# The high-part product of 512 columns, issued as two of 256 columns with the same weights

## The chip, the cores and the metric

The kernel runs on 1 core of one Trainium2 chip. The metric is the device time of one execution of the program in microseconds (us); a kernel's time is the median over its runs. Before the change it is 2643.83 us, the median of 3 runs (2641.62 to 2645.67).

## What is computed

Two transformer blocks, one after the other, on 256 tokens of 2048 features, in float32. The first has 16 heads of windowed attention and 16 of attention with a forget gate, then a gated feed-forward part with a short causal convolution. The second has twelve heads of dilated window attention and eight of block-sparse attention, two gates, and a feed-forward part with a squared ReLU. Almost all of the arithmetic is in the products with the large weight matrices:

```python
proj = h @ w_in[l]                       # 2048 x 4368
mix = jnp.concatenate([o_a, o_b], axis=-1) @ w_out[l]
u = causal_dwconv(h @ w_up[l], conv_w[l], conv_b[l])
y = (jax.nn.gelu(gate, approximate=True) * val) @ w_down[l]
...
proj = h @ w_in                          # 2048 x 11776
ya = ya.transpose(0, 2, 1, 3).reshape(Bsz, S, A_OUT) @ w_branch_a
yb = yb.transpose(0, 2, 1, 3).reshape(Bsz, S, B_WIDTH) @ w_branch_b
x = x + mixed @ w_out
x = x + jnp.square(jax.nn.relu(h2 @ w_up)) @ w_down
```

## The kernel before, in words

**Stages and tiles.** All activations lie transposed, features on the 128 partitions and the 256 tokens (`T`) along the free dimension. A weight matrix is cut into blocks of 128 x 128. `make_stages` (L171) lists the stages in order: `pre` and `in1` (projections of the first block), `out1`, then `up1_c` and `dn1_c` in three chunks (feed-forward of the first block), `in2` (projections of the second block), `mix2` (gates and branches), `out2`, and `up2_c` and `dn2_c` in four chunks. A stage is a loop of `iters` passes; a pass has `units` units of up to 16 blocks, and gives `nm` output tiles, each the sum over its blocks (`mtiles`: mostly 16; 14 in two of the `dn1` chunks; 8 in `out1`; 16, 16, 4 and 8 in `mix2`). Without `in2` there are 411 such tiles with 5936 blocks: 3 in `pre`, 32 in `in1`, 32 in `out1`, 88 in `up1`, 48 in `dn1`, 64 in `mix2`, 16 in `out2`, 64 in `up2`, 64 in `dn2`.

**High and low parts.** Float32 products are made of reduced-precision ones. ScalarE rounds each weight to its high part (`whi`, L996), VectorE takes the rest (`wlo` = raw - `whi`, L1271). An activation tile `hS` or `aS` holds its high part in columns 0 to 255 and its low part in columns 256 to 511. For each block two products are made (L740 and L741, and L677 and L678 in the wide start):

```python
one = mm(acc_bank[:, :], h_w, act, kk == 0, False)
mm(acc_bank[:, T:], l_w, act[:, 0:T], False, False)
```

The first has the high weights as the stationary operand and streams all 512 columns into one whole bank of PSUM (2 KB per partition): the high times high product in the left half, the high times low product in the right half. The second has the low weights and streams the 256 high columns, and adds into the right half. In the last block of a tile the two come in the other order (L743, L744), so that the product of 512 columns ends the tile and gives `mt_done`. Afterwards ScalarE copies one half out of the bank (L1049) and VectorE adds the other (L1341 and like lines). Banks `G0` and `G1` alternate from tile to tile; The third tile of `pre`, two tiles of each pass of `mix2` and the two wide starts (first passes of `up1_0` and `up2_0`, three tiles at once) also use `SB` banks: 272 blocks in all.

**What sets the order.** Every engine's program is written out by hand. On TensorE, `mtile` (L690) goes through the blocks of a tile; `carried` puts steps of the attention and norms between tiles and at half a tile. At the first and the middle block of a unit it waits for `lo_done`, at a tile's start for `ev_done` (the bank is free again). SyncE's queue loads raw weights into four slots ahead of that, ScalarE and VectorE split them up to three units ahead. `unit_used`, given by the first product of a unit, tells them that the slots of the unit before are free.

**`in2` is built another way** (L751 to L791): there the activations are the stationary operand and three blocks of weights, 384 columns, stream through: `x_h` with `h_w`, `x_h` with `l_w`, `x_l` with `h_w`. The first two have the same stationary operand. The change does not touch it.

All products go through the one helper `mm` (L654), so line L655 stands for nearly all of them. A call of it issues a load of the stationary operand and the product (the profile's PEld LDWEIGHTS and PE MATMUL). Transposes on TensorE have lines of their own (L844, L926).

Of the kernel before, what the change touches and what calls it, by code (L numbers as in the profile page):

```python
# [34 lines left out]
T = 256  # L35
# [172 lines left out]
def build(nc, dram, out):  # L208
# [8 lines left out]
    with ctx:  # L217
# [3 lines left out]
        def sem(name):  # L221
            return ctx.enter_context(nc.semaphore(name))
# [99 lines left out]
        mt_done = sem("mt_done")  # L322
# [76 lines left out]
        def input_of(st, p):  # L399

            on_a = st.name == "out1" or st.name[:3] in ("dn1", "up2") or (st.name == "mix2" and p >= 2)
            return aS if on_a else hS

        def is_wide(st, it):
            return st.wide and isinstance(it, int) and it == 0

        def accumulator(st, it, p):

            if st.name == "mix2" and p >= 2:
                return SB[p - 2]  # L410
            if st.name == "pre" and p == 2:
                return SB[2]
            return SB[p] if is_wide(st, it) and p in (2, 3) else G[st.bank(p)]
# [87 lines left out]
        def carried(engine, st, it, pos, step):  # L501

            if st.name in CARRIED and isinstance(it, int) and it == 0:
                source, steps = CARRIED[st.name]
                ST_NOW[engine] = source
                for name in steps.get(pos, ()):
                    step(name, ST[source].iters - 1)
                ST_NOW[engine] = st.name
# [138 lines left out]
        def w0(v):  # L647

            return not isinstance(v, int) or v > 0
# [3 lines left out]
        def _(pe):  # L653
            def mm(o, w, m, start, stop):  # L654
                return pe.matmul(o, w, m, start=start, stop=stop, skip_group_check=False)  # L655

            def wide_start(st):

                for p in range(2):
                    if st.g(0, p) > 1:  # L660

                        pe.wait_ge(ev_done, st.g(0, p) - 1)
                for kk in range(KT):

                    pe.wait_ge(h_ready, KT * FILL[st.name] + kk + 1)
                    act = input_of(st, 0)[:, kk, :]
                    for p in range(WIDE):
                        flat = st.start[p] + kk
                        k, within = flat // st.blocks, flat % st.blocks
                        slot = (st.ubase + k) % W_SLOTS  # L670
                        if within in (0, st.half):

                            pe.wait_ge(lo_done, st.piece(0, k, 0 if within == 0 else 1) + 1)
                        bank = accumulator(st, 0, p)
                        h_w, l_w = (w[:, slot, within * P:(within + 1) * P] for w in (whi, wlo))
                        if kk < KT - 1:
                            one = mm(bank[:, :], h_w, act, kk == 0, False)  # L677
                            mm(bank[:, T:], l_w, act[:, 0:T], False, False)  # L678
                            if kk == 0 and p == 0 and st.prev:

                                one.then_inc(unit_used, 1)
                        else:
                            one = mm(bank[:, T:], l_w, act[:, 0:T], False, False)
                            mm(bank[:, :], h_w, act, False, True).then_inc(mt_done, 1)
                            if p:

                                one.then_inc(unit_used, 1)

            def mtile(st, it, p, last):
                if is_wide(st, it) and p < WIDE:  # L690
                    if p == 0:
                        wide_start(st)
                        norm_sums(NORM_IN[st.name])
                    return
                carried(0, st, it, p, step)
                g = st.g(it, p)
                acc_bank = accumulator(st, it, p)
                X = input_of(st, p)
                first_block = {("out1", 1): 8, ("mix2", 3): A_SLOTS}.get((st.name, p % 2 if st.name == "out1" else p), 0)
                f = g - 1  # L700
                if st.name == "pre" and p == 2:
                    f = 0
                if st.name == "mix2":

                    f = g - 3 if not isinstance(it, int) or it else (f if p < 2 else 0)
                if w0(f) and not (is_wide(st, it) and p == WIDE):

                    pe.wait_ge(ev_done, f)
                n = st.mtiles[p]

                spreads = st.name in NORM_IN and isinstance(it, int) and it == 0 and p == (WIDE if st.wide else 2)
                for kk in range(n):
                    if kk == n // 2:
                        carried(0, st, it, p + 0.5, step)
                    if st.name == "pre" and p == 2 and kk == 8:
                        norm_sums(NORM_IN["pre"])
                    if spreads and kk == (4 if st.wide else 13):
                        norm_spread(NORM_IN[st.name])
                    flat = st.start[p] + kk
                    k, within = flat // st.blocks, flat % st.blocks  # L720
                    slot = (st.ubase + k) % W_SLOTS
                    if within in (0, st.half):

                        pe.wait_ge(lo_done, st.piece(it, k, 0 if within == 0 else 1) + 1)
                    if p == 0 and st.name in FILL and FILL[st.name] is not None:

                        pe.wait_ge(h_ready, KT * FILL[st.name] + kk + 1)
                    if st.name[:2] == "dn" and p == 0:

                        pe.wait_ge(a_ready, A_BASE["up" + st.name[2:]] + kk + 1)  # L730
                    if kk == 0 and (st.name, p) in (("mix2", 2), ("mix2", 3)):

                        pe.wait_ge(a_ready, A_BASE["in2"] + A_SLOTS + B_HEADS - (2 if p == 2 else 0))
                    if st.name == "out1" and p < 2 and kk in (0, n - 1):

                        pe.wait_ge(a_ready, 14 if kk == 0 else 15 + p)
                    act = X[:, first_block + kk, :]
                    h_w, l_w = (w[:, slot, within * P:(within + 1) * P] for w in (whi, wlo))
                    if kk < n - 1:
                        one = mm(acc_bank[:, :], h_w, act, kk == 0, False)  # L740
                        mm(acc_bank[:, T:], l_w, act[:, 0:T], False, False)  # L741
                    else:
                        one = mm(acc_bank[:, T:], l_w, act[:, 0:T], False, False)  # L743
                        end = mm(acc_bank[:, :], h_w, act, False, True)  # L744
                        end.then_inc(mt_done, 1)
                    if kk == 0 and p == WIDE if is_wide(st, it) and k < W_SLOTS else within == 0 and (st.prev or k):

                        one.then_inc(unit_used, 1)
# [44 lines left out]
            def norm_sums(n):  # L793

                src, _ = NORMS[n]
                if n == 0:

                    pe.wait_ge(const_in, 16)

                pe.wait_ge(*ACC_DONE[n])  # L800
                split_sum = n in (3, 5, 7)
                for c in range(2):
                    total = y[:, 0, c * P:(c + 1) * P] if src == "x" else acc[:, src, c * P:(c + 1) * P]
                    end = mm(SB[4 * c][:, 0:1], total, ones[:, 0:1], True, not split_sum)
                if split_sum:

                    pe.wait_ge(sqy, KT * ((n - 1) // 2))
                    for c in range(2):
                        end = mm(SB[4 * c][:, 0:1], sq2[:, c * P:(c + 1) * P], ones[:, 0:1], False, True)
                end.then_inc(nsum, 1)  # L810

            def norm_spread(n):


                pe.wait_ge(npow, n + 1)
                if n:
                    pe.wait_ge(ncopy, n)
                for c in range(2):
                    end = mm(SB[1][:, c * P:(c + 1) * P], rs[:, c:c + 1].to_broadcast([P, P]), ident, True, True)
                end.then_inc(nbc, 1)  # L820
# [1105 lines left out]
```

## Time and profile before

| | |
|---|---|
| median of 3 runs | 2643.83 us (2641.62 to 2645.67) |
| the profiled execution's own time | 2642.45 us |
| its span | 2640.7 us |
| TensorE products, busy | 2560.3 us (97%), 14612 products |
| TensorE weight loads, busy | 2248.0 us (85%), 14612 loads |
| VectorE busy | 1789.1 us (68%) |
| ScalarE busy | 1291.2 us (49%) |
| GpSimd busy | 280.0 us (11%) |
| mean granted TensorE clock | 0.991 of full |
| DMA | 461.42 MB, mean 175 GB/s |

The span is the time from the first to the last record of the execution. Products and loads of TensorE are recorded apart, because they overlap: the end of a product in the records is modelled, and a product's follower starts before that end. The start of each is recorded as it happens. A chain in order of time follows what ended last back through what released it, and so shows which engine's work made the length of each stretch.

### The profile page before, as it was taken

Reading aid. Unit: us, or ns where it says so; the run is one execution under the profiler, and the core shown is the slowest. Engines: PE = TensorE matmul, PEld = TensorE weight load, DVE = VectorE, ACT = ScalarE, POOL = GpSimd, SP = SyncE. Lnnn points to the kernel's source line nnn. Section 1 sums busy time; section 2 is a strip of 40 time slices with the busy share of each in tenths; the row PEclk is TensorE's granted clock in tenths of the full one; section 3 lists DMA queues with packets and bytes.
Section 4 is the critical chain, followed back from the end, with each engine's and each line's share of the span. In section 5 each row is a group of like instructions: output and inputs, shape, how many; then the busy total and the mean of one; then the engine's idle time right before and its main releaser. Section 6 shows DMA issues by size and latency. Waiting matters only on the chain.

```text
span 2640.7 us, 44360 instructions
## 1 busy us (share of the span) xinstructions
PE 2560.3 (97%) x14612; PEld 2248.0 (85%) x14612; DVE 1789.1 (68%) x2904; ACT 1291.2 (49%) x2374; POOL 280.0 (11%) x303
## 2 busy tenths in 40 slices
PE   7999979999999999979999999999999999999999
PEld 6888768888888888869999988887888888888888
DVE  7777779875886788675555556667766565665664
ACT  6656545434444444546555565455544444444443
POOL 1000133310330233130000000000100000000000
PEclk9999989999999999989999999999999999999999
DMA  6444435556555555525555545556555555555554
GB/s 226 147 148 137 155 128 172 187 174 197 182 179 183 191 189 184 188 93 192 171 162 173 166 133 187 188 178 203 185 177 190 185 183 189 186 186 186 184 188 137
DMA packets 163249, 461.42 MB, mean 175 GB/s; under 512 B 17962, under 2 KB 37310, under 8 KB 163134
## 3 DMA queue, kind: packets, MB, share of 16 engines
q1 hardware_dynamic: 163134, 459.91, 53.1%
q8 instruction: 69, 1.13, 0.2%
q14 instruction: 46, 0.38, 0.0%
HBM read 457.71 MB, written 2.13 MB: 174 GB/s over the span
## 4 chain that ended last, share of the span: by engine, by line
PE 85%; DVE 7%; ACT 4%; issue 2%; DMA 1%; POOL 1%; SPq 0%; POOLq 0%; DVEq 0%; ACTq 0%
PE G L655 75%; PE SB L655 8%; DVE wlo L1264 2%; DVE wlo L1271 1%; PE MB L655 1%; PE SB L844 1%; DVE sq L1582 1%; DVE x L438 1%; ACT y L1068 1%; POOL rs L1781 1%; DVE hS L1643 1%; DMA raw<-in_in 0%; ACT whi L996 0%; ACT vT L1161 0%; ACT hS L1201 0%
## 5 line engine op out<-in xcount | busy, mean ns | idle before, releaser
L655 PE MATMUL G<-hS,whi 128*128 128x512 f32 x3712 | 1312.9, 400 | 29.5 <-DVE wlo L1271 12.4
L655 PE MATMUL G<-hS,wlo 128*128 128x256 f32 x3712 | 1007.8, 282 | 0.0
L1271 DVE TENSOR_TENSOR wlo<-raw,whi 128x1024 fp32r<-128x1024 f32 (+3 forms) x790 | 904.0, 1185 | 93.9 <-ACT whi L996 78.3
L655 PEld LDWEIGHTS G<-hS,whi 128*128 128x128 f32 x3712 | 689.2, 189 | 186.1 <-DVE wlo L1271 14.3
L996 ACT ACTIVATE whi<-raw 128x1024 fp32r<-128x1024 f32 (+3 forms) x790 | 753.1, 999 | 70.5 <-DMA raw<-in_mix 27.1
L655 PEld LDWEIGHTS G<-hS,wlo 128*128 128x128 f32 x3712 | 704.0, 190 | 20.5
L655 PE MATMUL G<-aS,whi 128*128 128x512 f32 x1952 | 682.9, 399 | 2.4 <-DVE og L1341 2.2
L1049 ACT ACTIVATE tmp<-G 128x256 f32<-128x256 f32 x374 | 143.9, 385 | 952.4 <-PE G L655 951.8
L655 PE MATMUL G<-aS,wlo 128*128 128x256 f32 x1952 | 526.6, 281 | 6.9 <-DVE aS L462 4.6
L655 PEld LDWEIGHTS G<-aS,whi 128*128 128x128 f32 x1952 | 358.6, 188 | 81.6 <-DVE og L1341 3.4
L655 PEld LDWEIGHTS G<-aS,wlo 128*128 128x128 f32 x1952 | 368.7, 189 | 21.5 <-DVE aS L462 5.5
L1341 DVE TENSOR_TENSOR og<-G,tmp 128x256 f32<-128x256 f32 x144 | 61.0, 424 | 233.8 <-ACT tmp L1049 233.8
L1264 DVE TENSOR_TENSOR wlo<-raw,whi 128x512 fp32r<-128x512 f32 x240 | 151.3, 686 | 96.3 <-ACT whi L987 95.8
L655 PE MATMUL G<-whi,hS 128*128 128x384 f32 x640 | 175.2, 346 | 13.7 <-DVE hS L1643 10.8
L655 PE MATMUL SB<-whi,hS 128*128 128x384 f32 x640 | 172.4, 341 | 0.0
L987 ACT ACTIVATE whi<-raw 128x512 fp32r<-128x512 f32 x240 | 134.5, 629 | 54.7 <-PE G L655 26.1
L655 PEld LDWEIGHTS G<-whi,hS 128*128 128x128 f32 x640 | 118.7, 192 | 15.3 <-issue 6.5
L1755 POOL TENSOR_TENSOR heads<-sq,rsb 128x256 f32<-128x256 f32 x88 | 70.3, 799 | 462.0 <-DVE sq L1341 460.7
L655 PEld LDWEIGHTS SB<-whi,hS 128*128 128x128 f32 x640 | 116.2, 188 | 0.3
L655 PE MATMUL G<-wlo,hS 128*128 128x384 f32 x320 | 108.6, 340 | 0.0
L655 PE MATMUL SB<-wlo,hS 128*128 128x384 f32 x320 | 107.0, 334 | 0.0
L1352 DVE TENSOR_TENSOR heads<-G,tmp 128x256 f32<-128x256 f32 x71 | 30.1, 424 | 97.8 <-ACT tmp L1049 97.8
(168 smaller groups left out, 1885.9 us busy)
## 6 DMA issues: line engine op xcount, KB each, us to landing
raw<-in_up SPq DMA_DIRECT2D x304, 512.0 KB, 4.7
raw<-in_dn SPq DMA_DIRECT2D x160, 512.0 KB, 4.6
raw<-in_in SPq DMA_DIRECT2D x192, 256.0 KB, 3.2
raw<-in_in SPq DMA_DIRECT2D x64, 512.0 KB, 4.6
raw<-in_out SPq DMA_DIRECT2D x64, 512.0 KB, 4.9
raw<-in_dn SPq DMA_DIRECT2D x64, 448.0 KB, 3.8
raw<-in_mix SPq DMA_DIRECT2D x64, 384.0 KB, 3.1
raw<-in_mix SPq DMA_DIRECT2D x64, 320.0 KB, 3.3
```

The lines of the kernel that those rows point to most:

```text
L438: chain(eng.tensor_tensor(x[:, tiles, :], x[:, tiles, :], y[:, tiles, :], ALU.add))
L655: return pe.matmul(o, w, m, start=start, stop=stop, skip_group_check=False)
L844: end = pe.transpose(bank[:, a * P:(a + 1) * P], pr[:, a * P:(a + 1) * P], ident)
L987: act.activation(dst[:, :, part, :], raw8[:, IN2_SLOT(j), :].rearrange("p (k n) -> p k n", k=KPG), ACT.Copy).then_inc(hi_done, 1)
L996: act.activation(whi[:, slot, a * P:b * P], raw[:, h0 % RAW_SLOTS, 0:(b - a) * P], ACT.Copy).then_inc(hi_done, 1)
L1049: act.activation(tmp[:, st.bank(p), :], accumulator(st, it, p)[:, T:], ACT.Copy, scale=scale).then_inc(tmp_done, 1)
L1068: end = act.activation(probs[s][:, cols], probs[s][:, cols], ACT.Exp, bias=nm[:, m, n:n + 1], accum_out=den[:, s, n:n + 1])
L1264: dve.tensor_tensor(l_w[:, :, part, :], raw8[:, IN2_SLOT(j), :].rearrange("p (k n) -> p k n", k=KPG), h_w[:, :, part, :].bitcast(F32), ALU ...
L1271: dve.tensor_tensor(wlo[:, slot, a * P:b * P], raw[:, h0 % RAW_SLOTS, 0:(b - a) * P], whi[:, slot, a * P:b * P].bitcast(F32), ALU.subtract ...
L1341: dve.tensor_tensor(dest, A, B, ALU.add).then_inc(ev_done, 1)
L1352: dve.tensor_tensor(dest, A, B, ALU.add).then_inc(summed, 1)
L1755: pool.tensor_tensor(ub[p][:, 2:2 + T], sq[:, p % 2 * T:(p % 2 + 1) * T], rsb[:, 0, :], ALU.mult).then_inc(u_scaled, 1)
```

## The change

A helper `high` is put beside `mm`. It issues the product of the high weights whole if it is the first or the last of its tile (`start` or `stop` is set), and otherwise as two: columns 0 to 255, then columns 256 to 511, with the same weights, the same bank and the same activation tile. All four places that issued the product of 512 columns in `wide_start` and `mtile` call it. `in2`, the attention and the norms are as they were. Where a product that gives `unit_used` or `mt_done` is split, the second half gives it.

```diff
+            def high(bank, w, act, start, stop):
+
+                if start or stop:
+                    return mm(bank[:, :], w, act, start, stop)
+                mm(bank[:, 0:T], w, act[:, 0:T], False, False)
+                return mm(bank[:, T:], w, act[:, T:], False, False)
+
...
-                            one = mm(bank[:, :], h_w, act, kk == 0, False)
+                            one = high(bank, h_w, act, kk == 0, False)
                             mm(bank[:, T:], l_w, act[:, 0:T], False, False)
...
-                            mm(bank[:, :], h_w, act, False, True).then_inc(mt_done, 1)
+                            high(bank, h_w, act, False, True).then_inc(mt_done, 1)
...
-                        one = mm(acc_bank[:, :], h_w, act, kk == 0, False)
+                        one = high(acc_bank, h_w, act, kk == 0, False)
                         mm(acc_bank[:, T:], l_w, act[:, 0:T], False, False)
                     else:
                         one = mm(acc_bank[:, T:], l_w, act[:, 0:T], False, False)
-                        end = mm(acc_bank[:, :], h_w, act, False, True)
+                        end = high(acc_bank, h_w, act, False, True)
```

Lines behind the helper move down by 7 (L724 becomes L731, L1271 becomes L1278).

On TensorE, the end of one tile and the start of the next around the first transposes of `vT` (L858), near the program's start, before the change (`G` is the accumulation bank, `hS` the activations, `whi` and `wlo` the weights):

```order
L655 MATMUL G<-hS,whi 128x512
L655 MATMUL G<-hS,wlo 128x256
L655 MATMUL G<-hS,whi 128x512
L655 MATMUL G<-hS,wlo 128x256 x2
L655 MATMUL G<-hS,whi 128x512
L858 MATMUL SB<-cs,vT 128x128 [waits ev_done,rows_in_sb]
L858 MATMUL SB<-cs,vT 128x128
L655 MATMUL G<-hS,whi 128x512 [waits lo_done,ev_done]
L655 MATMUL G<-hS,wlo 128x256
L655 MATMUL G<-hS,whi 128x512
L655 MATMUL G<-hS,wlo 128x256
```

The same place with the change:

```order
L655 MATMUL G<-hS,whi 128x256 x2
L655 MATMUL G<-hS,wlo 128x256
L655 MATMUL G<-hS,whi 128x256 x2
L655 MATMUL G<-hS,wlo 128x256 x2
L655 MATMUL G<-hS,whi 128x512
L865 MATMUL SB<-cs,vT 128x128 [waits ev_done,rows_in_sb]
L865 MATMUL SB<-cs,vT 128x128
L655 MATMUL G<-hS,whi 128x512 [waits lo_done,ev_done]
L655 MATMUL G<-hS,wlo 128x256
L655 MATMUL G<-hS,whi 128x256 x2
L655 MATMUL G<-hS,wlo 128x256
```

Inside a tile all products are now of 256 columns, three to a block; the last product of a tile and the first of the next stay at 512 columns, and where nothing stands between two tiles they still follow each other. Nothing moves on the other engines.

## Rows read from the trace of the kernel before

**Rows 1.** The page: busy time of the engines, and the chain that ended last

```profile
PE 2560.3 (97%) x14612; PEld 2248.0 (85%) x14612; DVE 1789.1 (68%) x2904; ACT 1291.2 (49%) x2374; POOL 280.0 (11%) x303
...
PE 85%; DVE 7%; ACT 4%; issue 2%; DMA 1%; POOL 1%; SPq 0%; POOLq 0%; DVEq 0%; ACTq 0%
```

**Rows 2.** The chain in order of time: start us, us, what

```profile
799.57 255.46 PE G L655 x1446
...
2099.77 537.31 PE G L655 x3041
```

**Rows 3.** The page's groups: busy us, mean ns of one, idle before, releaser

```profile
L655 PE MATMUL G<-hS,whi 128*128 128x512 f32 x3712 | 1312.9, 400 | 29.5 <-DVE wlo L1271 12.4
L655 PE MATMUL G<-hS,wlo 128*128 128x256 f32 x3712 | 1007.8, 282 | 0.0
...
L655 PE MATMUL G<-aS,whi 128*128 128x512 f32 x1952 | 682.9, 399 | 2.4 <-DVE og L1341 2.2
L1049 ACT ACTIVATE tmp<-G 128x256 f32<-128x256 f32 x374 | 143.9, 385 | 952.4 <-PE G L655 951.8
...
L1341 DVE TENSOR_TENSOR og<-G,tmp 128x256 f32<-128x256 f32 x144 | 61.0, 424 | 233.8 <-ACT tmp L1049 233.8
```

**Rows 4.** Timeline of TensorE's products at a tile's end: start us, us, what

```profile
1003.14 0.28 PE L655 MATMUL G<-hS,wlo 128*128 128x256 f32 x1
1003.26 0.40 PE L655 MATMUL G<-hS,whi 128*128 128x512 f32 x1
1003.50 0.40 PE L655 MATMUL G<-hS,wlo 128*128 128x256 f32 x2
1003.74 0.63 PE L655 MATMUL G<-hS,whi 128*128 128x512 f32 x2
1004.21 0.28 PE L655 MATMUL G<-hS,wlo 128*128 128x256 f32 x1
1004.32 0.40 PE L655 MATMUL G<-hS,whi 128*128 128x512 f32 x1
```

**Rows 5.** Timeline of TensorE's weight loads in the same stretch

```profile
1003.14 0.19 PEld L655 LDWEIGHTS G<-hS,whi 128*128 128x128 f32 x1
...
1004.21 0.19 PEld L655 LDWEIGHTS G<-hS,whi 128*128 128x128 f32 x1
```

**Rows 6.** Timeline, nine transposes of 128 columns in `in2`: products, then loads

```profile
1538.46 1.20 PE L844 MATMUL SB<-cs,y 128*128 128x128 f32 x9 [0.55 <-ACT y L1075]
...
1538.46 0.96 PEld L844 LDWEIGHTS SB<-cs,y 128*128 128x128 f32 x9 [0.87 <-ACT y L1075]
```

**Rows 7.** Timeline of products at half the clock; three blocks from first to last row

```profile
1830.35 0.63 PE L655 MATMUL G<-hS,whi 128*128 128x512 f32 x1
...
1832.27 0.63 PE L655 MATMUL G<-hS,whi 128*128 128x512 f32 x1
```

**Rows 8.** That stretch: us, busy of each engine, PEclk, DMA share, GB/s

```profile
1830.06:1833.40 3.34, 3.34 (x12) 2.79 (x12) 3.31 (x6) 2.71 (x5) 1.20 (x1) 0.50 0.78 242
```

**Rows 9.** Timeline after a wait, a tile of `up2_0`; 13 blocks, first to last row

```profile
1942.00 0.40 PE L655 MATMUL G<-aS,whi 128*128 128x512 f32 x1
1942.23 0.28 PE L655 MATMUL G<-aS,wlo 128*128 128x256 f32 x1
1942.35 0.39 PE L655 MATMUL G<-aS,whi 128*128 128x512 f32 x1
...
1943.28 0.28 PE L655 MATMUL G<-aS,wlo 128*128 128x256 f32 x1
1943.39 0.39 PE L655 MATMUL G<-aS,whi 128*128 128x512 f32 x1
...
1946.51 0.39 PE L655 MATMUL G<-aS,whi 128*128 128x512 f32 x1
```

**Rows 10.** The chain in order of time, two tiles of 16 blocks in `mix2`

```profile
1595.92 11.20 PE G L655 x64
```

**Rows 11.** Timeline of products in `in2`; 12 products between the rows' starts

```profile
1539.85 0.51 PE L655 MATMUL SB<-whi,hS 128*128 128x384 f32 x2
...
1541.93 0.33 PE L655 MATMUL SB<-whi,hS 128*128 128x384 f32 x1
```

## The prediction

> **What bounds the kernel now.** I read the page's busy shares and its chain first, then the chain in order of time, then the groups of instructions, and last the starts of single products. TensorE is busy for 97% of the span and holds 85% of the chain that ended last [rows 1]. The chain in order of time shows what this means: stretches such as 537.31 us with 3041 products of the program's G banks follow each other without a wait [rows 2]. The reader is to see there that nothing but the pace of the products on TensorE sets the end. The other engines wait for it: ScalarE's evacuation stands idle for 952.4 us behind the G products, VectorE's gain of `og` for 233.8 us behind ScalarE [rows 3].
>
> So the unit of the whole argument is one weight block: one product of 512 columns with the high part of the weights (`whi`) and one of 256 with the low part (`wlo`), 768 columns, two weight loads. Its pace now is 2 x 537.31 / 3041 = 0.3534 us, and 2 x 255.46 / 1446 = 0.3533 us in an earlier stage [rows 2]. The durations of single matmuls (400 and 282 ns, [rows 3]) must not be added up, since they overlap: the page shows 0.40 us for a product whose follower starts 0.235 us later. Only starts and counts over a stretch tell the pace.
>
> **The change, term by term.** There are 5936 such blocks in 411 output tiles: 3712 + 1952 of them are in the groups shown [rows 3], the other 272 write SB banks. First and last block of each tile stay whole, so 5936 - 822 = 5114 blocks are split. Each split removes one product of 512 columns and adds two of 256. Since the matmul call issues its own load, each adds a load of 128 columns as well: the page counts 14612 loads for 14612 products, also in stage `in2`, where two products in a row have the same stationary operand [rows 1]. Nothing else is added: the same columns go through the array, in the same order into the same bank; no wait, transfer or instruction of another engine moves. The lanes ahead of TensorE (raw weights, split weights) have the same work at the same places.
>
> *Term 1, the added load.* It needs no time of its own if it fits behind a product of 256 columns. Now every second load does that already: the loads of `whi` start with the `wlo` product, at 1003.14 and 1004.21, and the product that needs them starts 0.12 and 0.11 us later [rows 4, 5]. How fast loads can follow each other is seen where the products are short: nine transposes of 128 columns, each with its load, give (1.20 - 0.27) / 8 = 0.116 us from product to product at most, with the first gap in it; their loads alone give (0.96 - 0.14) / 8 = 0.10 us [rows 6]. Three such pairs take 0.31 to 0.35 us, under the 0.353 us of a block. I take nothing for the load itself. The margin is thin: a few ns per product.
>
> *Term 2, the columns.* Two halves have the columns of the whole. What counts is whether a product has a cost of its own beside its columns. The end of a tile shows it, because there two products of 256 and then two of 512 stand together. The two of 256 start at 1003.50 and the next at 1003.74, so 0.120 us each; the two of 512 start there and the next at 1004.21, so 0.235 us each [rows 4]. Twice 0.120 is 0.240 where the whole took 0.235: 0.005 us more for a split. Counted from the block instead, three products of 256 at 0.120 take 0.360 us against 0.3533 us, 0.0067 us more. I take the second, since after the change the inner products are all of 256 columns, one behind the other, and the pair in rows 4 is the only place where this is so now.
>
> The Trainium skill, page "TensorE: Matmul & The Clock Gate", section "Back-to-back issue gap", gives a product at the full clock N / 2.4 ns and a fixed 2.5 ns. By that rule a split would cost 2.5 ns, and the sum would be 5114 x 0.0025 = 12.8 us, an estimate from the page, against the 34 us below. The trace doesn't agree in full: a block takes more than this rule gives it.
>
> *Term 3, what is hidden.* At half the clock one block takes (1832.27 - 1830.35) / 3 = 0.640 us [rows 7], and there an added load or a small fixed cost has room. The stretch shown is 3.34 us long [rows 8], so this takes off a few blocks and I leave it out. Waits before a tile (a few us each) stay what they are.
>
> **Sum.** 5114 x 0.0067 = 34 us on top of the profiled execution, which took 2642.45 us (span 2640.7): 2676 us. The median of the runs shown is 2643.83, 1.4 us above that execution, well inside my error. A change of 0.2%, 5.3 us, is about what a measurement of this kernel can tell from none: that is 1.0 ns per split block, so all turns on a few ns.
>
> **Bounds of term 2.** Downward: the same 768 columns have a tighter pace in the trace. In the first tile after a wait, 13 blocks take 1946.51 - 1942.00 = 4.51 us, 0.347 us each [rows 9]; in `mix2` a block takes 11.20 / 32 = 0.350 us [rows 10]. Upward: at the full clock 768 columns need half of 0.640, 0.320 us. The block takes 0.0333 us more. If all of that belongs to the two loads or the two products as such, it is 0.0167 us each. In `in2`, products of 384 columns start every (1541.93 - 1539.85) / 12 = 0.1733 us [rows 11], 0.0133 over 0.160, so the same reading gives 0.0133 us there. Both of these mixes have 384 columns per load on average, which is why neither can tell a cost per column from a cost per load; the rows at the tile's end lie between, and I stand with them.
>
> **Rivals.**
>
> *Faster: the tight pace comes to stay.* The 0.3533 us is not a floor, for 0.347 was seen. Loose and tight stretches differ by how starts of loads and products fall against each other: whether `wlo`'s product follows after 0.11 or 0.12 us. With equal products the rhythm may settle in the tight form, 3 x 0.1157 = 0.347 us. That gives 5114 x 0.0063 = 32 us less, 2610 us; with the `mix2` pace of 0.350 it gives 5114 x 0.0033 = 17 us less, 2626 us. It decides as soon as products of 256 follow each other in under 0.1175 us. For it: between two of 512, a `wlo` product often takes 0.11 [rows 4, 9]. Against it: the pair without a 512 between takes 0.120.
>
> *No change.* The time goes by columns alone: 0.235 is 2 x 0.1175, and 0.353 stays. For it: mid-tile, 512 columns take twice what 256 take, within the 0.01 us of the rows. Against it: again the pair.
>
> *Much slower: a fixed cost per load or product.* At 0.0133 to 0.0167 us for each added pair, the sum is 68 to 85 us, 2710 to 2728 us. For it: the overhead over 0.320 is the same per load in two mixes. Against it: by this the two products of 512 in rows 4 should take 0.230 us, and they take 0.235. The skill's page "Perfetto Trace Analysis", section "Matmuls", says that larger matmuls are more efficient than smaller ones; it gives no number for this size.
>
> *Issue becomes the bound.* TensorE's queue now takes four instructions per block and would take six. Pairs at 0.116 us in a burst of nine [rows 6] give 0.348 us, no cost. But these may have been queued during the wait ahead of them; the longest steady run of pairs is at 0.1733 us [rows 11], and if that were a limit, a block would take 0.520 us and the kernel 5114 x 0.167 = 850 us more. I hold the burst for the better evidence. The skill's section "Wait — 56ns, not 53.3ns?" of the page first named puts 62 ns on a MATMUL that the sequencer's own code decodes; if loads cost as much, a pair would take 124 ns and a block 0.372 us, an estimate of 96 us more. No row here shows such a pace.
>
> **How the numbers follow.** The forecast, +5 to +7 ns per block: chance 0.40. No change, under 1 ns: 0.13. Faster: 0.25, of which 0.05 lies under 2609 us. The fixed cost: 0.18. Issue: 0.04, mostly outside the range. Slower by over 0.2% is 0.40 + 0.18 + 0.04 = 0.62. The range goes from the tight pace to the full fixed cost, 2609 to 2729 us; some 0.12 is left out at its ends. The likeliest case's own range is 2664 to 2684 us.
>
> **What would show it.** In the changed kernel the page should count 19726 products and as many loads, and the chain should still be TensorE's for about 85%. In the middle of a tile the products of 256 should start every 0.120 us, and a long stretch of the chain should give 46 products (a tile of 16 blocks) in 5.75 us, where 32 take 5.65 now. Tiles of 5.56 us would show the faster rival, 5.65 us no change, 5.85 us or more the fixed cost. Idle time before loads put down to "issue" inside a tile would show the queue. I am wrong outright if the time moves while the tile's length does not, for then the cost or gain is in a wait, and I name none.

## The result and the profile after

The changed kernel takes 2672.07 us (median of 4 runs, 2670.13 to 2674.89), the kernel before 2642.72 us beside it (median of 4 runs, 2639.23 to 2645.67). The ratio is 1.0109, with a 95% interval of 1.0093 to 1.0125: 29.35 us or 1.1% slower. The forecast was 2676 us, in a range of 2609 to 2729.

The page of the changed kernel first, its lines of busy shares, of the chain and of the same groups as in [rows 1, 3]:

```profile
PE 2593.1 (97%) x19726; PEld 2521.2 (94%) x19726; DVE 1789.0 (67%) x2904; ACT 1288.4 (48%) x2374; POOL 281.4 (11%) x303
...
PE 85%; DVE 7%; ACT 3%; issue 2%; DMA 1%; POOL 1%; SPq 0%; POOLq 0%; DVEq 0%; ACTq 0%
...
L655 PE MATMUL G<-hS,whi 128*128 128x256 f32 (+1 forms) x6960 | 1332.2, 292 | 30.0 <-DVE wlo L1278 13.6
...
L655 PE MATMUL G<-hS,wlo 128*128 128x256 f32 x3712 | 1013.6, 283 | 0.0
...
L1056 ACT ACTIVATE tmp<-G 128x256 f32<-128x256 f32 x374 | 143.9, 385 | 991.4 <-PE G L655 991.4
...
L1348 DVE TENSOR_TENSOR og<-G,tmp 128x256 f32<-128x256 f32 x144 | 60.9, 423 | 243.3 <-ACT tmp L1056 243.3
```

There are 5114 more products and 5114 more loads than in [rows 1]. Weight loading is now busy for 94% where it was 85%, and the chain is TensorE's for 85% as before. The waits ahead of tiles have hardly moved: the idle time of the `hS,whi` group is 30.0 us where it was 29.5 [rows 3]. ScalarE and VectorE do the same work and only stand idle longer behind TensorE (991.4 for 952.4, 243.3 for 233.8 us). So the time is in the products. The chain in order of time shows how much it is in a tile of 16 blocks:

```profile
812.29 259.00 PE G L655 x2074
...
1959.20 710.33 PE G L655 x5704
```

The longest stretch has 124 tiles of 46 products: 5.728 us a tile. The kernel before has 123 tiles of 32 products there, in this row of its chain:

```profile
1941.55 695.53 PE G L655 x3936
```

That is 5.655 us a tile. The difference, 0.0738 us, is 5.3 ns for each of the 14 split blocks, and 5114 x 0.0053 = 27 us: nearly all of what was measured. Both stretches ran at the full clock (granted clock 1.00), and so did the longest stretch of every run below. TensorE's products in the middle and at the end of a tile and at the start of the next, in the timeline of the changed kernel:

```profile
2042.16 0.28 PE L655 MATMUL G<-hS,wlo 128*128 128x256 f32 x1
2042.28 0.40 PE L655 MATMUL G<-hS,whi 128*128 128x256 f32 x2
2042.52 0.28 PE L655 MATMUL G<-hS,wlo 128*128 128x256 f32 x1
2042.64 0.40 PE L655 MATMUL G<-hS,whi 128*128 128x256 f32 x2
...
2044.68 0.40 PE L655 MATMUL G<-hS,wlo 128*128 128x256 f32 x2
2044.92 0.63 PE L655 MATMUL G<-hS,whi 128*128 128x512 f32 x2
2045.39 0.28 PE L655 MATMUL G<-hS,wlo 128*128 128x256 f32 x1
2045.51 0.39 PE L655 MATMUL G<-hS,whi 128*128 128x256 f32 x2
...
2046.57 0.40 PE L655 MATMUL G<-hS,whi 128*128 128x256 f32 x2
```

In the middle, products of 256 start every 0.12 us, one block every 0.36 us (2042.16 to 2042.52), without a gap.

One stage pays more than this. In `mix2` the pace before was 0.350 us a block [rows 10], and two tiles there now take

```profile
1614.26 11.45 PE G L655 x92
```

11.45 us for 11.20, so 0.25 us for 28 split blocks, 8.9 ns each. A whole pass with its two small tiles (4.25 us for 4.23) takes 0.27 us more for 36 split blocks, the 16 passes 4.3 us, where 5.3 ns each would give 3.1.

### The profile page after: what moved, and what is told of

It is laid out like the page before. It is cut to its first block, busy times and chain, and to the rows that moved or that the text cites. A ratio compares the mean times of both kernels' runs of the same rounds, so it can differ in the third digit from the quotient of the medians.

```text
span 2673.2 us, 54588 instructions
## 1 busy us (share of the span) xinstructions
PE 2593.1 (97%) x19726; PEld 2521.2 (94%) x19726; DVE 1789.0 (67%) x2904; ACT 1288.4 (48%) x2374; POOL 281.4 (11%) x303
## 4 chain that ended last, share of the span: by engine, by line
PE 85%; DVE 7%; ACT 3%; issue 2%; DMA 1%; POOL 1%; SPq 0%; POOLq 0%; DVEq 0%; ACTq 0%
PE G L655 76%; PE SB L655 8%; DVE wlo L1271 1%; DVE wlo L1278 1%; PE MB L655 1%; PE SB L851 1%; DVE sq L1589 1%; DVE x L438 1%; ACT y L1075 1%; POOL rs L1788 1%; DVE hS L1650 1%; DMA raw<-in_in 0%; ACT vT L1168 0%; DMA x<-in_xT 0%; ACT whi L994 0%
## 5 line engine op out<-in xcount | busy, mean ns | idle before, releaser
L655 PE MATMUL G<-hS,whi 128*128 128x256 f32 (+1 forms) x6960 | 1332.2, 292 | 30.0 <-DVE wlo L1278 13.6
L655 PEld LDWEIGHTS G<-hS,whi 128*128 128x128 f32 x6960 | 1089.9, 192 | 47.0 <-DVE wlo L1278 15.1
L1278 DVE TENSOR_TENSOR wlo<-raw,whi 128x1024 fp32r<-128x1024 f32 (+3 forms) x790 | 903.4, 1184 | 91.1 <-ACT whi L1003 75.6
L655 PEld LDWEIGHTS G<-hS,wlo 128*128 128x128 f32 x3712 | 695.9, 192 | 7.9
L655 PE MATMUL G<-aS,whi 128*128 128x256 f32 (+1 forms) x3620 | 692.9, 292 | 2.1 <-DVE og L1348 2.1
L1056 ACT ACTIVATE tmp<-G 128x256 f32<-128x256 f32 x374 | 143.9, 385 | 991.4 <-PE G L655 991.4
L655 PEld LDWEIGHTS G<-aS,whi 128*128 128x128 f32 x3620 | 564.1, 191 | 10.7 <-DVE og L1348 3.3
L655 PEld LDWEIGHTS G<-aS,wlo 128*128 128x128 f32 x1952 | 364.0, 191 | 13.3 <-DVE aS L462 5.1
L1348 DVE TENSOR_TENSOR og<-G,tmp 128x256 f32<-128x256 f32 x144 | 60.9, 423 | 243.3 <-ACT tmp L1056 243.3
L1271 DVE TENSOR_TENSOR wlo<-raw,whi 128x512 fp32r<-128x512 f32 x240 | 151.2, 685 | 96.0 <-ACT whi L994 95.4
```

The costliest lines, as they stand in the source:

```text
L1056: act.activation(tmp[:, st.bank(p), :], accumulator(st, it, p)[:, T:], ACT.Copy, scale=scale).then_inc(tmp_done, 1)
L1271: dve.tensor_tensor(l_w[:, :, part, :], raw8[:, IN2_SLOT(j), :].rearrange("p (k n) -> p k n", k=KPG), h_w[:, :, part, :].bitcast(F32), ALU ...
L1278: dve.tensor_tensor(wlo[:, slot, a * P:b * P], raw[:, h0 % RAW_SLOTS, 0:(b - a) * P], whi[:, slot, a * P:b * P].bitcast(F32), ALU.subtract ...
L1348: dve.tensor_tensor(dest, A, B, ALU.add).then_inc(ev_done, 1)
```

## The experiments

Two theories lead to such a pace. By the **fixed cost**, each pair of load and product has a price of its own beside its columns, 13.3 ns as the 384-column rows give it (0.1733 over 0.160 us [rows 11]), and a pair of N columns takes (N + 32) / 2.4 ns. By the **cost per column**, a column takes 0.46 ns instead of 0.417 (the 0.3534 us of a block over its 768 columns), and a split costs something only in how its halves meet. Both fit the block of before nearly, since it has 384 columns per pair. What the fixed cost must explain is that a block took 0.3534 us then, and not (768 + 64) / 2.4 = 0.3467 us. Below, the tile by the fixed cost stands as "by the rule": columns plus 32 for each product, over 2.4. For the kernel before it is 5.547 us (measured 5.655), for the changed kernel 5.733 (measured 5.728).

In the diffs `...` marks lines left out, and an edit that is made alike at several places (in the wide start and in `mtile`) is shown once.

**All products of 512 columns.** The low product covers the whole activations too, so low times low is added to the result; one run.

```diff
-mm(bank[:, T:], l_w, act[:, 0:T], False, False)
+mm(bank[:, :], l_w, act, False, False)
```

> Every product of the weight blocks streams 512 columns: the low weights are multiplied with both halves of the activation too (this adds the low times low product, which the kernel before leaves out). A block is then 1024 columns and two loads. Theory F (each load and product together costs a fixed 13.3 ns over its columns at 2.4 GHz, and unequal sizes side by side cost another 6.7 ns per block): a product every 0.2267 us, a tile of 16 blocks in 7.25 us, with the load of 128 columns fully behind each product. Theory C (cost goes by columns, 0.46 ns each, and the 0.120 us of the 256-column products after the change is the pace at which loads can follow): a product every 0.235 us, a tile in 7.5 us. The whole: F about +585 us, C about +690 us over the kernel before.

Measured: 3217.65 us (the kernel before 2642.91 beside it), 575 us more where the fixed cost gave about 585. In the chain in order of time and in TensorE's timeline:

```profile
982.76 444.12 PE G L655 x1958
```

```profile
2300.08 0.39 PE L655 MATMUL G<-aS,whi 128*128 128x512 f32 x1
2300.31 0.39 PE L655 MATMUL G<-aS,wlo 128*128 128x512 f32 x1
```

A product of 512 takes 444.12 / 1958 = 0.2268 us; the rule gives 0.2267, the cost per column 0.2356. The 0.235 us of two products of 512 in [rows 4] is therefore no price of 512 columns.

**All inner products of 384 columns.** Inner blocks keep their 768 columns in two equal products; a quarter of the high product's columns is left out there (128 of 512; the expectation's "third" is a slip), and the low product covers 128 columns more, so the output is not the reference's. The wide starts are as before. One run.

```diff
-one = mm(acc_bank[:, :], h_w, act, kk == 0, False)
-mm(acc_bank[:, T:], l_w, act[:, 0:T], False, False)
+one = mm(acc_bank[:, :] if kk == 0 else acc_bank[:, P:], h_w, act if kk == 0 else act[:, P:], kk == 0, False)
+mm(acc_bank[:, T:] if kk == 0 else acc_bank[:, P:], l_w, act[:, 0:T] if kk == 0 else act[:, 0:T + P], False, False)
```

> All blocks of a tile but the first and the last issue two products of 384 columns instead of one of 512 and one of 256 (the columns 128 to 511 of the bank and 384 columns of the activation; what is left out is a third of the high product's columns, and the output is not the reference's). Same columns, same loads, equal sizes. Theory F: 0.1733 us per product, 0.3467 us per block against 0.3533, so a tile of 16 in 5.56 us and the kernel 30 to 35 us faster than before. Theory C: 0.1767 us per product, 0.353 us per block, tile 5.65 us, no change.

Measured: 2611.43 us (before 2642.91). The chain and TensorE's timeline:

```profile
1922.66 683.41 PE G L655 x3936
```

```profile
2300.97 0.34 PE L655 MATMUL G<-aS,wlo 128*128 128x384 f32 x1
2301.15 0.34 PE L655 MATMUL G<-aS,whi 128*128 128x384 f32 x1
2301.32 0.33 PE L655 MATMUL G<-aS,wlo 128*128 128x384 f32 x1
```

There are the same columns and pairs as before, but 683.41 / 123 = 5.556 us a tile: the rule but for 9 ns. With equal sizes the loss of 0.108 us a tile is gone. So the cost per column falls, and the kernel before has, beside the rule, a loss of 6.7 ns a block that belongs to its mix of sizes. I call it the loose rhythm; the tight pace of [rows 9], 0.347 us, is the rule.

**The order kept at the end of a tile.** In the kernel before the last block turns its two products round, so that two of 256 and then two of 512 meet there. Here large and small alternate throughout.

```diff
-one = mm(acc_bank[:, T:], l_w, act[:, 0:T], False, False)
-end = mm(acc_bank[:, :], h_w, act, False, True)
+one = mm(acc_bank[:, :], h_w, act, False, False)
+end = mm(acc_bank[:, T:], l_w, act[:, 0:T], False, True)
```

> The kernel before with one edit: in the last block of a tile the 512-column product is issued first, as in all other blocks, so that 512 and 256 alternate through the whole program and no two of the same size stand together. The same products, loads and columns. Theory F with the addition that the pairs at a tile's end throw the rhythm off (the loose pace of 0.3533 us starts behind them): 0.3467 us per block, a tile in 5.55 us, up to 39 us faster than before. Rival: unequal sizes cost 6.7 ns per block wherever they stand: 5.65 us per tile, no change.

Measured: 2638.19 us (median of 7 runs, 2626.86 to 2640.3), before 2642.91 (11 runs, 2638.16 to 2647.77); ratio 0.9967, interval 0.9951 to 0.9982. Five long stretches of its chain in order of time:

```profile
425.67 127.86 PE G L655 x736
...
560.18 228.74 PE G L655 x1318
...
795.20 255.74 PE G L655 x1446
...
1057.24 83.83 PE G L655 x482
...
1937.34 695.57 PE G L655 x3936
```

For 32 products, one tile of 16 blocks, these are 5.559, 5.554, 5.660, 5.565 and 5.655 us: the second has 228.74 / 1318 x 32 = 5.554. The same program, strictly alternating in all of them, has either rhythm, and the tight and the loose stretches lie on two sides of a wait of TensorE (it waits before 795.20 and before 1057.24). The kernel before is loose in all five (232.77 us for the second). This also goes with the unusual spread of the runs, 13 us, since the last stretch alone is worth 12 us (123 tiles of 0.10 us). The turned pairs at a tile's end are thus not what causes the loose rhythm, or not alone. The expectation that taking them away would restore the tight pace everywhere failed.

That a pair can turn the rhythm can be seen in the kernel before. The tile of [rows 9] is tight up to its turned pair, and the next one is loose from its start, without a wait between:

```profile
1947.55 0.40 PE L655 MATMUL G<-aS,whi 128*128 128x512 f32 x1
...
1952.14 0.40 PE L655 MATMUL G<-aS,whi 128*128 128x512 f32 x1
```

Those are 13 blocks again, in 4.59 us for 4.51. It isn't so behind every wait: the first tile of the stretch at 799.57 [rows 2] is loose from its start.

**Split 384 and 128.** Does the load still fit behind a shorter product? One run.

```diff
-mm(bank[:, 0:T], w, act[:, 0:T], False, False)
-return mm(bank[:, T:], w, act[:, T:], False, False)
+mm(bank[:, 0:T + P], w, act[:, 0:T + P], False, False)
+return mm(bank[:, T + P:], w, act[:, T + P:], False, False)
```

> The change, but cut into 384 and 128 columns. The load of the 256-column product and the one behind the 128-column product then have only a short product to hide behind. If a load needs about 0.110 us from start to the next product's start and is hidden behind 256 columns: block = 0.173 + 0.110 + 0.120 = 0.403 us, 0.043 us over the change's 0.360, tile about 6.3 us, kernel 5114 x 0.043 = 220 us slower than the change. If issue or anything else by the instruction were the limit (0.120 us for any product): 0.173 + 0.120 + 0.120 = 0.413 us. If loads were not on the path at all (theory F alone, 0.0667 us for 128 columns): 0.360 us, no change against the change.

Measured: 2900.11 us (before 2642.91). The chain, TensorE's timeline of products (a row x2 there holds the product of 384 and that of 128), and its timeline of loads:

```profile
2101.96 598.17 PE G L655 x4304
```

```profile
2300.57 0.33 PE L655 MATMUL G<-aS,wlo 128*128 128x256 f32 x1
2300.74 0.40 PE L655 MATMUL G<-aS,whi 128*128 128x384 f32 x2
2300.97 0.33 PE L655 MATMUL G<-aS,wlo 128*128 128x256 f32 x1
...
2301.78 0.33 PE L655 MATMUL G<-aS,wlo 128*128 128x256 f32 x1
```

```profile
2300.52 0.19 PEld L655 LDWEIGHTS G<-aS,wlo 128*128 128x128 f32 x1
2300.62 0.31 PEld L655 LDWEIGHTS G<-aS,whi 128*128 128x128 f32 x2
2300.92 0.19 PEld L655 LDWEIGHTS G<-aS,wlo 128*128 128x128 f32 x1
2301.03 0.31 PEld L655 LDWEIGHTS G<-aS,whi 128*128 128x128 f32 x2
```

A tile takes 598.17 / 4304 x 46 = 6.393 us, 0.665 us more than with halves of 256, which is 0.048 us for each of its 14 split blocks (the expectation had 0.043 and a tile of about 6.3 us). The three blocks of these rows take (2301.78 - 2300.57) / 3 = 0.403 us each where halves of 256 take 0.360.

The `wlo` product starts no later than it should: 0.23 us behind the product of 384 (2300.34 to 2300.57), where the fixed cost gives 0.240 for the two. It is the product after it that is late, by 0.17 us instead of 0.12 (2300.57 to 2300.74). The loads show why. With the product of 128 begins the load for `wlo` (2300.52), and the load after that begins 0.10 and 0.11 us later in the two pairs of rows. No two loads of the long stretch start closer than 0.108 us. A product of 128 columns, 0.067 us by the rule, doesn't cover that distance, and the time that is missing comes out one product later. A product of 256, at 0.120 us, covers it, so the 0.120 us is not the pace of the loads.

The Trainium skill, page "TensorE: Matmul & The Clock Gate", section "LDWEIGHTS (loading the stationary operand)", gives P / 1.2 ns for a load, 107 ns for 128 columns; as the distance between two loads' starts the trace agrees within 2 ns, while a load's own row shows 0.19 us.

**The order turned in every second block.** Sizes then run 512, 256, 256, 512, 512, 256 and so on; columns and pairs are those of before.

```diff
-if kk < n - 1:
+if kk % 2 == 0:
...
-end = mm(acc_bank[:, :], h_w, act, False, True)
-end.then_inc(mt_done, 1)
+end = mm(acc_bank[:, :], h_w, act, False, kk == n - 1)
+if kk == n - 1:
+    end.then_inc(mt_done, 1)
```

> The kernel before with the two products of every second block in turned order, so that sizes run 512, 256, 256, 512, 512, 256, 256 and so on (the order at a tile's end, everywhere). Same products, loads and columns. Theory F says (N + 32) / 2.4 ns for each, 0.3467 us per block, if nothing is lost between unequal sizes: tile of 16 in 5.547 us, kernel up to 39 us faster. In run e3 and in the kernel before two paces were seen, 5.547 and 5.653 us per tile, each lasting for whole stages. Rival, from the rows at a tile's end in the kernel before (256, 256, 512, 512 in 0.709 us): 0.3545 us per block, a tile in 5.67 us, 5 to 7 us slower than before.

Measured: 2616.41 us (median of 4 runs, 2614.78 to 2617.49), before 2643.21 (10 runs, 2639.21 to 2645.1); ratio 0.9904, interval 0.9887 to 0.992. **This beats both kernels.** The chain and TensorE's timeline:

```profile
554.95 229.84 PE G L655 x1318
...
1924.31 685.81 PE G L655 x3936
```

```profile
2300.16 0.39 PE L655 MATMUL G<-aS,wlo 128*128 128x256 f32 x2
2300.39 0.63 PE L655 MATMUL G<-aS,whi 128*128 128x512 f32 x2
2300.86 0.40 PE L655 MATMUL G<-aS,wlo 128*128 128x256 f32 x2
2301.09 0.63 PE L655 MATMUL G<-aS,whi 128*128 128x512 f32 x2
```

The two stretches have 5.580 and 5.576 us a tile: 29 to 33 ns of the 108 ns are left of the rhythm's loss. So the tile is not at the fixed cost's 5.547 either, and where the 29 ns come from is not shown. (The expectation says of the kernel before too that whole stages went at the tight pace. It did so only for single tiles, as in [rows 9].) Two blocks take 0.70 us (2300.16 to 2300.86), within these rows' 10 ns; the rival's 0.709 would have given 5.67 us a tile.

**Every second inner block split.** In the two wide starts all inner blocks stay split.

```diff
-def high(bank, w, act, start, stop):
+def high(bank, w, act, start, stop, whole=False):
...
-if start or stop:
+if start or stop or whole:
...
-one = high(acc_bank, h_w, act, kk == 0, False)
+one = high(acc_bank, h_w, act, kk == 0, False, kk % 2 == 0)
```

> The change in odd blocks only (in the stages that mtile issues; all blocks in the two wide starts): sizes inside a tile run 256, 256, 256, 512, 256. 7 of 16 blocks are split. Theory F: 1536 columns and five products in two blocks, (1536 + 160) / 2.4 = 0.7067 us, 0.3533 us per block, if the irregular rhythm costs nothing: tile 5.65 us, within 5 us of the kernel before. If the loose rhythm of the kernel before stays beside the added pair: 0.3533 + 0.0067 = 0.360 us per block, the same as the full change, +30 us. A plain share of the change's cost, which any theory without the rhythm gives, would be +15 us (tile 5.69 us).

Measured: 2650.21 us (median of 7 runs, 2649.0 to 2652.58), before 2643.21; ratio 1.003, interval 1.0018 to 1.0041. The chain:

```profile
1947.53 697.30 PE G L655 x4797
```

123 tiles of 39 products, 5.669 us each; by the rule 5.640. Half of the split blocks cost 7 us, not half of 29: less than the proportional share and more than nothing. The tile is 0.02 us above the 5.65 of the fixed cost without a rhythm's loss. Where one block in two is split, the loss of the rhythm shrinks from 108 ns a tile to 29, and this pays for most of the seven added pairs (93 ns).

**All blocks split, first and last too.**

```diff
-if start or stop:
-    return mm(bank[:, :], w, act, start, stop)
-mm(bank[:, 0:T], w, act[:, 0:T], False, False)
-return mm(bank[:, T:], w, act[:, T:], False, False)
+mm(bank[:, 0:T], w, act[:, 0:T], start, False)
+return mm(bank[:, T:], w, act[:, T:], False, stop)
```

> Every block of a tile is split, the first and the last too, so that all products of the weight blocks are of 256 columns. Theory F: 48 products of 0.120 us, tile 5.76 us; the tile of the changed kernel takes 5.727 us, so +0.033 x 411 = 13 us over the change, about 43 us over before. Rival (the cost of the change sits at the borders between 512 and 256 columns, and equal products of 256 would run at 0.1157 us): tile 5.55 us, some 40 us faster than before.

Measured: 2682.44 us (median of 4 runs, 2681.18 to 2688.91), before 2643.21 again; ratio 1.0161, interval 1.0142 to 1.0179. The chain:

```profile
1961.79 714.40 PE G L655 x5952
```

0.1200 us for each product, 5.761 us a tile, 5.760 by the rule. The 822 blocks split on top of the change cost 2682.44 - 2672.07 = 10.4 us, 12.6 ns each. That is close to the fixed cost in full, 13.3 ns: there was no loss of rhythm left to give back. (The two medians are of different sets of runs; the kernel before differs by 0.5 us between them.)

**The low product into the other half of the bank.** The `wlo` product adds to the same columns that the second half of the `whi` product has just written. If a conflict there makes the rhythm loose, writing `bank[:, 0:T]` should end it. The two halves of the bank are added in the end, so the result is the same. Once on the kernel before, and once on the turned order.

```diff
-mm(acc_bank[:, T:], l_w, act[:, 0:T], False, False)
+mm(acc_bank[:, 0:T], l_w, act[:, 0:T], False, False)
```

> The kernel before, but the product of the low weights is added into the left half of the bank (columns 0 to 255) instead of the right; the halves are summed in the end, so the result is the same. Sizes, order and loads as before. Question: where does the loose rhythm (5.653 us per tile against 5.547 by (N + 32) / 2.4 ns) come from. If it comes from the product of 256 columns following closely on the columns of the bank that the product of 512 has just written: the loose rhythm goes, tile 5.547 us, kernel up to 39 us faster than before. If it comes from the order of sizes alone: 5.653 us per tile, no change.

> Run e5 (every second block in turned order, 5.573 us per tile) with the low product in the left half as in e8. If columns just written matter: 5.547 us per tile, 0.026 x 411 = 11 us faster than e5. If the order of sizes alone matters: 5.573 us per tile, no change against e5, 26 us faster than before.

Measured: 2642.16 us (median of 10 runs, 2639.03 to 2647.73), before 2643.12 (13 runs, 2637.62 to 2645.83), ratio 0.9999, interval 0.9989 to 1.0009; with the turned order 2617.25 (4 runs, 2615.53 to 2618.09), ratio 0.9899, interval 0.9882 to 0.9915. The chains of the two kernels:

```profile
1942.17 695.52 PE G L655 x3936
```

```profile
1926.91 685.81 PE G L655 x3936
```

695.52 us where the kernel before has 695.53, and 685.81 where the turned order has 685.81: which half is written makes no difference, neither to the loose rhythm nor to what is left of it in the turned order.

The rule against all of it, in us for a tile of 16 blocks:

| kernel | products | columns | by the rule | measured |
|---|---|---|---|---|
| before | 32 | 12288 | 5.547 | 5.655 |
| order kept | 32 | 12288 | 5.547 | 5.554 and 5.655 |
| turned order | 32 | 12288 | 5.547 | 5.576 |
| inner products of 384 | 32 | 12288 | 5.547 | 5.556 |
| half split | 39 | 12288 | 5.640 | 5.669 |
| changed kernel | 46 | 12288 | 5.733 | 5.728 |
| all split | 48 | 12288 | 5.760 | 5.761 |
| all of 512 | 32 | 16384 | 7.253 | 7.258 |
| 384 and 128 | 46 | 12288 | 5.733 | 6.393 |

## Why the prediction was right, and where not

*What bounds the kernel* was right: the chain's share is unchanged, and the time moved with the length of the tile (5.728 us, forecast 5.75). The counts came out as worked out (19726 products and loads).

*Term 1, the load is hidden*, was right: loads can follow each other every 0.108 us, and pairs now start every 0.120 us. The margin is 12 ns a product. With a product of 128 columns in the block the load stands open and the block takes 0.048 us more. (The 0.10 us that was read from nine loads before is a little short, since the second of them started early.)

*Term 2, the columns*, was right in its spacing and mis-sized in its sum. Products of 256 take 0.120 us and a split block 0.360, as read from the pair at a tile's end. But the term took 6.7 ns for every split block, and the first ones of a tile cost less. Behind the tile's start three split blocks take 1.06 us (2045.51 to 2046.57) where three of 0.360 take 1.08; the two whole blocks ahead of them take about what they took (0.71 us, from the second product of the pair, 2044.80, to 2045.51). So a tile's 14 splits cost 14 x 6.6 ns = 92 ns less 19 ns, 5.3 ns each, and the sum is 27 us instead of 34. `mix2` adds 1.2 us to it (4.3 for 3.1). The last us up to the 29.35 measured is within the spread of the runs.

*Term 3, half the clock*, stayed small as assumed, and was the other way round in the profiled executions. These windows of the changed kernel (us, busy time of each engine, granted clock, DMA share, GB/s) lay at full clock in the execution of before:

```profile
63.70:70.40 6.70, 6.65 (x28) 5.72 (x29) 5.47 (x17) 1.43 (x7) 0.00 (x0) 0.51 0.71 229
568.80:572.20 3.40, 3.40 (x17) 3.25 (x17) 3.40 (x5) 2.17 (x3) 0.00 (x0) 0.52 0.48 129
```

In return the execution of before has one that the changed kernel's lacks:

```profile
277.00:280.40 3.40, 3.40 (x15) 3.21 (x15) 1.13 (x5) 0.39 (x1) 0.70 (x1) 0.50 0.00 0
```

The profiled execution is 2.8 us above the median of its kernel, and 32.4 us above that of before. Its mean granted clock was 0.989, that of the profiled execution of before 0.991. The other three executions of the changed kernel, at 0.990 and 0.991, took 2670.13 to 2672.69 us. So the excess goes with the clock; no run was made to test it. What the second of the two stretches shows is that the fixed cost is not seen at half the clock. In TensorE's timeline of it:

```profile
569.20 0.41 PE L655 MATMUL G<-aS,wlo 128*128 128x256 f32 x1
569.42 0.63 PE L655 MATMUL G<-aS,whi 128*128 128x256 f32 x2
...
571.76 0.41 PE L655 MATMUL G<-aS,wlo 128*128 128x256 f32 x1
```

Four blocks take 2.56 us, 0.640 each, in three products as in two [rows 7].

*The rival of a fixed cost* had the mechanism and was argued away with a wrong reading. Against it I held that two products of 512 took 0.235 us and not 0.230; that is how starts fall where the sizes change, and I took it for a price of the columns. The changed kernel shows the same 0.235 at its tile ends (2044.92 to 2045.39 for two), though its tile as a whole takes no more than the rule gives; the products behind make it up. With all products of 512 columns, one takes 0.2268 us. Its price of 68 us did not come because a split also takes away the 6.7 ns that its block loses by the rhythm: 13.3 - 6.7 = 6.6 ns, the very 6.7 that the forecast found by subtracting 0.3533 from 0.360. The forecast was near because it took both numbers from the trace, not because it knew what they were made of; in that it was lucky, for without a loose rhythm to lose, a split costs more than twice as much (12.6 ns a block, where all blocks are split on top).

*The faster rival* saw rightly that 0.3533 us is no floor, and wrongly that equal products would go at 0.1157: the tight pace is that of 384 columns per pair. *No change* fell with 0.120 against 0.1175. *Issue* fell too: 5952 products in one stretch started every 0.120 us. The Trainium skill's rule of N / 2.4 + 2.5 ns, page "TensorE: Matmul & The Clock Gate", section "Back-to-back issue gap", would give 0.109 us for 256 columns and 0.216 for 512; the page gives it for the isolated product and says that a stream of loads and products is spaced otherwise. The runs show 0.120 and 0.2268, with a load for each product.

**What stays open.** Why a mix of 512 and 256 columns settles in the loose rhythm, or in the tight one: the writing into the same columns is excluded, the turned pair at a tile's end alone is not enough, the granted clock is 1.00 in both, and the experiments have no further cause to offer. What the traces show is only where it changes: at a turned pair or at an interruption. Nor was it told apart whether the 13.3 ns belong to the load or to the product, since every product here issues its own load.

## What to carry to other kernels

Where TensorE's pace is the bound and each product brings its own weight load, count pairs as well as columns: a split that adds nothing but a pair had a price of 13 ns here, and looked cheaper (5.3 ns) only since the kernel lost half of that already. Compare the pace of a long stretch with that of the most regular stretch in the same trace before deciding what a column costs. When products of two sizes alternate, try the order: turning every second block gave 1.0%, with the same work.

## What the runs showed of the hardware that was not expected

- A pair of load and product of this kernel at the full clock takes (N + 32) / 2.4 ns to within 0.2 ns for N of 256 and 512 (0.1200 and 0.2268 us), and 0.1733 us for 384 [rows 11]; at half the clock the added 13.3 ns are not seen (0.640 us for 768 columns).
- A strictly alternating stream of 512 and 256 columns runs at 0.3471 us a block through one stretch of 1318 products and at 0.3534 through another of 3936, in one execution, both at granted clock 1.00.
- Loads of 128 columns start no closer than 0.108 us behind each other. One is hidden behind a product of 256 columns (0.120 us) and not behind one of 128, and the delay shows one product later: the product of 256 behind that of 128 starts in time, and the one after it 0.17 us later instead of 0.12.
